# Even layers of a diffusion backbone step in two token units, the second half a stage behind the first

**Trace summary.** One profiled execution on the slowest core, in us unless ns is written; L12 is line 12 of the kernel. 1 busy time (PEld: TensorE's weight loads), 2 busy tenths in 40 slices (PEclk: granted clock), 3 DMA queues, 4 the chain that ended last, 5 costly groups with the idle time before them and its releaser, 6 DMA issues.

```text
span 2216.1 us, 26382 instructions; the slowest of 8 cores (2192.4 to 2216.1 us)
## 1 busy us (share of the span) xinstructions
PE 1964.6 (89%) x11280; PEld 957.0 (43%) x11280; DVE 1103.8 (50%) x1620; ACT 798.7 (36%) x1234; POOL 176.1 (8%) x218
## 2 busy tenths in 40 slices
PE   1466989999999999999984489999999998999997
PEld 0132444444454544444431144444444554444446
DVE  0478665531247465321377876653223747542226
ACT  1576344330025443310137844533101445332014
POOL 0000130000000310000000003100000022000000
PEclk9777989999999999999997789999999999999998
DMA  9742224545341026554140112365643302332212
GB/s 196 143 84 52 39 38 77 104 87 114 77 140 56 1 49 121 97 106 85 38 86 0 19 22 39 54 124 89 112 82 112 99 22 39 58 57 46 50 29 106
DMA packets 26124, 163.35 MB, mean 74 GB/s; under 512 B 2940, under 2 KB 5524, under 8 KB 9112
## 3 DMA queue, kind: packets, MB, share of 16 engines
q0 software_dynamic: 18432, 131.34, 33.1%
q1 hardware_dynamic: 7576, 30.33, 3.8%
HBM read 286.63 MB, written 6.34 MB: 132 GB/s over the span
## 4 chain that ended last, share of the span: by engine, by line
PE 75%; DVE 12%; DMA 5%; ACT 5%; issue 3%; another core or an unknown queue 0%; SPq 0%; ACTq 0%; DVEq 0%
PE pb L655 74%; DVE XS L966 4%; DVE BIG L974 2%; DMA XS<-xin 2%; ACT BIG L828 2%; DVE BIG L1092 2%; DVE XS L974 1%; DMA RING<-ffn_w 1%; PE pb L792 1%; ACT BIG L831 1%; DMA RING<-w_ada 1%; DVE BIG L966 1%; ACT HB L828 1%; DVE XS L971 0%; ACT L828 0%
## 5 line engine op out<-in xcount | busy, mean ns | idle before, releaser
L655 PE MATMUL pb<-HB,RING 128*128 128x512 bf16 x3648 | 839.7, 392 | 38.9 <-ACT HB L828 13.0
L655 PE MATMUL pb<-BIG,RING 128*128 128x512 bf16 (+1 forms) x3968 | 862.3, 375 | 7.9 <-ACT BIG L831 7.6
L655 PEld LDWEIGHTS pb<-HB,RING 128*128 128x128 bf16 x3648 | 363.4, 101 | 492.3 <-issue 59.8
L655 PEld LDWEIGHTS pb<-BIG,RING 128*128 128x128 bf16 x3968 | 382.8, 99 | 424.2 <-ACT BIG L831 10.4
L974 DVE SCALAR_TENSOR_TENSOR BIG<-pb,BIG 128x512 bf16<-128x512 f32 x384 | 265.4, 691 | 350.5 <-ACT BIG L828 350.1
L828 ACT ACTIVATE BIG<-pb 128x512 bf16<-128x512 f32 (+1 forms) x432 | 256.2, 596 | 501.9 <-PE pb L655 470.2
L974 DVE SCALAR_TENSOR_TENSOR XS<-pb,MOD,XS 128x512 f32<-128x512 f32 (+1 forms) x196 | 144.2, 739 | 561.7 <-PE pb L655 561.4
L828 ACT ACTIVATE HB<-XS 128x512 bf16<-128x512 f32 (+1 forms) x196 | 121.7, 621 | 697.3 <-DVE XS L974 697.2
L966 DVE TENSOR_TENSOR XS<-XS,pb 128x1024 f32<-128x1024 f32 (+1 forms) x200 | 232.4, 1174 | 10.4 <-PE pb L792 7.5
L655 PE MATMUL pb<-BIG 128*128 128x512 bf16 (+4 forms) x568 | 123.3, 359 | 103.9 <-ACT BIG L831 94.3
L828 ACT ACTIVATE HB<-XS,B2T,G2T 128x512 bf16<-128x512 f32 x168 | 127.0, 803 | 50.5 <-DVE XS L966 50.5
(11 more groups left out here) (76 smaller groups left out, 829.7 us busy)
## 6 DMA issues: line engine op xcount, KB each, us to landing
RING<-ffn_w POOLq DMA_DIRECT2D x64, 1024.0 KB, 8.4
RING<-w_ada POOLq DMA_DIRECT2D x48, 1024.0 KB, 12.9
RING<-w_in_ab POOLq DMA_DIRECT2D x8, 1024.0 KB, 9.3
BIG<-pd SPq DMA_DIRECT2D x4, 2048.0 KB, 10.7
BIG<-w_out_c SPq DMA_DIRECT2D x4, 2048.0 KB, 8.5
XS<-xin SPq DMA_DIRECT2D x8, 768.0 KB, 49.4
RING<-w_out_ab POOLq DMA_DIRECT2D x4, 1024.0 KB, 8.1
yout<-XS SPq DMA_DIRECT2D x8, 512.0 KB, 2.8
```

What stands on the lines that cost most here:

```text
L655: return q.run(e.matmul(out, lhsT=lhsT, rhs=rhs, start=start, stop=stop, **kw))
```

**Timings so far.**

- median of 3 runs: 2225.27 us (2218.71 to 2379.66)
- profiled execution, its own time: 2217.69 us
- its span, slowest core: 2216.1 us (cores: 2192.4 to 2216.1)
- TensorE busy: 1964.6 us, 89%
- VectorE busy: 1103.8 us, 50%
- ScalarE busy: 798.7 us, 36%
- chain that ended last: PE 75%, DVE 12%, DMA 5%, ACT 5%

**Computes.**

```python
for l in range(DEPTH):
    sh1, sc1, g1, sh2, sc2, g2 = ada_mod(cond, w_ada[l], b_ada[l])     # silu(cond) @ w_ada + b
    h = x * (1 + sc1) + sh1
    if l % 2 == 0:
        xa, ga, ub, vb = jnp.split(h @ w_in_ab[j], 4, axis=-1)
        ya = lru_mixer(xa, ga, ...)   # conv of width 4, r and i gates, one scan per direction, * gelu(ga)
        yb = sgu_mixer(ub, vb, ...)   # gelu(u) * (128x128 position mix of layer_norm(gelu(v)))
        mix = jnp.concatenate([ya, yb], axis=-1) @ w_out_ab[j]
    else:
        mix = fourier_mixer(h) @ w_out_c[j]
    x = layer_norm(DEEPNORM_ALPHA * x + g1 * mix, ...)
    h = x * (1 + sc2) + sh2
    f = jnp.square(jax.nn.relu(h @ ffn_w1[l])) @ ffn_w2[l]
    x = layer_norm(DEEPNORM_ALPHA * x + g2 * f, ...)
```

**Patch.** The tokens of an even layer form two units: blocks 0 and 1, and block 2. `BIG` is split in two areas, one for each unit, so that the hidden activations of blocks 0 and 1 can be written while block 2 is still in its mixers. The first unit's recurrence in layer 2 has the w2 groups of layer 1's block 2 between its steps (`filler`); in layer 0 it has `w_ada`. The second unit's recurrence, gating mixer and output projection have w1 groups of blocks 0 and 1 between their steps (`more`). Block 2's w1 comes last, and reloads six of the eight w1 tiles; `w_in_ab` and `w_out_ab` are loaded once per unit, and in layer 1 six tiles of `ffn_w2` twice. The ring gives out the slot that was released first, and x is loaded in two parts. The scan of each direction is one instruction per unit.

```diff
+BLOCKS = ((0, 1), (2,))
     def ring(self):
-        i = self.slot
-        while i in self.busy:
-            i = (i + 1) % NSLOT
-        self.slot = (i + 1) % NSLOT
+        open_ = [i for i in range(NSLOT) if self.tenant[i] is None or self.tenant[i].at is not None]
+        i = min(open_, key=lambda i_: self.tenant[i_].at if self.tenant[i_] else -1)
...
+    def ada(l, nb):
+        t = o.load("w_ada", l, nb)
+        o.step("ada", l, nb, t, o.bank("mod0", l, nb))
+        o.release(t, "ada", l, nb)
...
+    def lru(l, u, txa, tga):
...
+        for p in range(5):
+            # gr of p
+            yield "g", p
+            # rst, scan of p-1, exp of p, xa of p+1, fin and hsum of p-1, amin of p
+            yield "n", p
+            # gi of p, conv of p+1
+            yield "c", p
+            # ga of p-1
+            yield "i", p
+            # xcb of p+1, asq, asqrt, gx of p
+            yield "q", p
+            # u of p
+            yield "u", p
...
+    def even_layer(l, tiles, filler):
...
+        for at, p in lru(l, 0, *tiles):
...
+            if l and (at == "u" or (at == "i" and p in (0, 1))):
+                next(filler, None)
...
+        for _ in sgu_mix(l, 0, tu):
+            drive(background, 2)
...
+        for b in BLOCKS[0]:
+            for dc in oproj(l, b):
+            # txa, tga = loads of w_in_ab 0 and 1 for the second unit
+        agen = ada_gen(l + 1)
+        def w1_stream():
+            queue = [(0, 0), (1, 0), (0, 1), (1, 1)] + [(fq, b) for fq in range(2, 8) for b in BLOCKS[0]]
+            nxt = []
+            for fq, b in queue:
+                for fl in range(4):
+                    w1_group(l, fq, b, fl)
+                    if fl == 3 and b == 1 and fq < 6:
+                        o.release(w1t[fq], "w1", l, fq * 4 + 3, 1)
+                        if fq < 2:
+                            w1t[fq + 2] = o.load("ffn_w1", l, fq + 2)
+                        else:
+                            next(agen)
+                            nxt.append(fq + 2)
+                    elif fl == 3 and b == 0 and nxt:
+                        f = nxt.pop(0)
+                        w1t[f] = o.load("ffn_w1", l, f)
+                    yield
...
+        for at, p in lru(l, 1, txa, tga):
+            more({"x": 2, "c": 2, "g": 1, "n": 2, "i": 1, "q": 1, "u": 1}[at] if p < 4 else 1)
...
+        for _ in gv:
+            more(1)
...
+        for _ in sgu_mix(l, 1, tu):
+            more(1)
...
+        for dc in oproj(l, 2):
...
+            more(1)
+        kept = (6, 7)
+        for _ in w:
+            drive(background, 2)
+        again = {fq: o.load("ffn_w1", l, fq) for fq in (0, 1)}
+        while background:
+            drive(background)
+        for fq in kept + tuple(range(6)):
+            w1t[fq] = again.get(fq, w1t[fq])
+            for fl in range(4):
+                w1_group(l, fq, 2, fl)
...
```

More of the change, by code:

```diff
@@ L43 @@
 WD = (512, 512, 512, 256, 256)
+BLOCKS = ((0, 1), (2,))
+TILES = (range(0, 8), range(8, 12))
+LAST = (1, 2)
 def blk(b):
@@ L51, in whole, with unit @@
     return min(b, 2)
+def unit(b):
+    return 0 if b < 2 else 1
 class Tile:
@@ L110, in load, with release @@
         return t
[L113 to L125, removed]
+    def release(self, tile, *end):
+        tile.end = end
+        tile.at = len(self.steps)
 def drive(gens, n=1):
@@ L141, in work_order, with norm_later, need, trickle @@
     pend = []
+    zq = []
     stat = {}
     background = []
-    pre = {}
     wout = {}
[L146 to L150, removed]
+    w1t = {}
+    unfinished = set()
+    def norm_later(li, b):
+        unfinished.add((li, b))
+        background.append(ln_parts(li, b))
+    def need(li, b):
+        while (li, b) in unfinished:
+            drive(background)
+    def trickle(n, only=None):
+        for s in [s for s in xq if only is None or unit(s[1]) == only][:n]:
+            xq.remove(s)
             o.step("x", *s)
             xdone.add(s)
+    def ada(l, nb):
+        t = o.load("w_ada", l, nb)
+        o.step("ada", l, nb, t, o.bank("mod0", l, nb))
+        o.release(t, "ada", l, nb)
     def ada_gen(l):
         for nb in range(12):
-            t = o.load("w_ada", l, nb)
-            o.step("ada", l, nb, t, o.bank("mod0", l, nb))
-            t.end = ("ada", l, nb)
+            ada(l, nb)
             yield
-    def z_step(li, b, dc):
+    def z_step(li, b, n, dcs, bk, pool):
         if li:
-            assert (li - 1, whole(b), dc) in xdone
-        pend.append((li, b, dc))
+            assert (li - 1, whole(b), dcs[n]) in xdone, (li, b, dcs[n])
+        o.step("z", li, b, n, dcs, bk, pool)
+        o.free(bk)
+        pend.append((li, b, n, dcs))
+    def flush_z():
+        while zq:
+            z_step(*zq.pop(0))
     def sums(keep=0):
         while len(pend) > keep:
[L168 to L172, removed]
+            li, b, n, dcs = pend.pop(0)
+            if n == 0:
+                stat[b] = o.bank("lnv", li, 4 if li == 7 and b == 2 else b, hold=True)
+            o.step("sum", li, b, n, dcs, stat[whole(b)])
     def ln_parts(li, b):
@@ L199, in ln_parts @@
                 xq.append((li, b, k0 + 1))
[L201 to L205, removed]
+        unfinished.discard((li, b))
+    natural = tuple(range(KC))
     def oproj(l, b):
@@ L210, in oproj @@
             t = wout[l][dc // 4]
-            o.step("op", l, b, dc, t, o.bank("z", li, b, dc))
-            t.end = ("op", l, b, dc)
-            z_step(li, b, dc)
+            bk = o.bank("z", li, b, dc, hold=True)
+            o.step("op", l, b, dc, t, bk)
+            z_step(li, b, dc, natural, bk, True)
             sums(3)
             drive(background, 1 if dc < 4 else 2)
-            yield
-        background.append(ln_parts(li, b))
-    def even_pre(l, nq=4):
-        j = l // 2
[L221 to L239, removed]
-        trickle(len(xq))
[L241 to L336, removed]
@@ new lines, in oproj, with w1_group, w2_group, xa @@
+            yield dc
+        norm_later(li, b)
+    def w1_group(l, fq, b, fl):
+        need(2 * l, b)
+        o.step("w1", l, fq, b, fl, w1t[fq], o.bank("w1.hid", l, fq * 4 + fl, b))
+    def w2_group(l, dcs, n, b, t, late=False, pool=False):
+        li = 2 * l + 1
+        bk = o.bank("z", li, b, dcs[n], hold=True)
+        o.step("w2", l, dcs[n], b, t, bk)
+        zq.append((li, b, n, dcs, bk, pool))
+        if not late:
+            flush_z()
+            sums(3)
+    def lru(l, u, txa, tga):
+        bs = BLOCKS[u]
+        def xa(c4):
+            for b in bs:
+                o.step("xa", l, c4, b, txa, o.bank("xa.copy", l, c4, b))
+            if c4 == 3:
+                o.release(txa, "xa", l, 3, bs[-1])
+        def conv(c4):
+            if u == 0:
+                o.step("edge", l, u, c4)
+            for k in range(4):
+                o.step("conv", l, u, c4, k)
+        o.step("xap0", l, u)
+        for b in bs:
+            need(2 * l - 1, b)
+        xa(0)
+        yield "x", -1
+        conv(0)
+        o.step("xcb", l, u, 0)
+        yield "c", -1
+        for p in range(5):
+            gates = []
+            if p < 4:
+                for d in range(2):
+                    for b in bs:
+                        bk = o.bank("exp", l, p, d, b, hold=True)
+                        o.step("gr", l, p, d, b, bk)
+                        gates.append((d, b, bk))
+            yield "g", p
+            if p:
+                for d in range(2):
+                    o.step("rst", l, u, p - 1, d)
+                    o.step("scan", l, u, p - 1, d)
+            for d, b, bk in gates:
+                o.step("exp", l, p, d, b, bk)
+                o.free(bk)
+            if p < 3:
+                xa(p + 1)
+            if p:
+                for d in range(2):
+                    o.step("fin", l, u, p - 1, d)
+                o.step("hsum", l, u, p - 1)
+            if p < 4:
+                for d in range(2):
+                    o.step("amin", l, u, p, d)
+            yield "n", p
+            if p < 4:
+                for d in range(2):
+                    for b in bs:
+                        o.step("gi", l, p, d, b, o.bank("gi.tanh", l, p, d, b))
+            if p < 3:
+                conv(p + 1)
+            yield "c", p
+            if p:
+                for b in bs:
+                    o.step("ga", l, p - 1, b, tga, o.bank("ya", l, p - 1, b))
+                if p == 4:
+                    o.release(tga, "ga", l, 3, bs[-1])
+            yield "i", p
+            if p < 3:
+                o.step("xcb", l, u, p + 1)
+            if p < 4:
+                for k in ("asq", "asqrt", "gx"):
+                    for d in range(2):
+                        o.step(k, l, u, p, d)
+            yield "q", p
+            if p < 4:
+                for d in range(2):
+                    o.step("u", l, u, p, d)
+            yield "u", p
@@ new lines, in sgu_v, with sgu_mix @@
+    def sgu_v(l, u, tile):
+        for t in TILES[u]:
```

(302 more changed lines are left out.)

466 lines of the change are left out of this document (245 added, 221 removed).

**Outcome.** The kernel now needs 4.6% more time.

| | before | after |
|---|---|---|
| the runs compared | 2218.71 to 2225.74 us | 2323.26 and 2328.18 us |
| median of 4 runs | 2225.51 us | 2357.83 us |
| ratio | | 1.0461, 95% interval 1.0410 to 1.0512 |
| profiled execution, its own time | 2217.69 us | 2323.26 us |
| its span | 2216.1 us | 2321.5 us |

The median after holds two executions in which one die ran slower, which the ratio leaves out. The kernel became 4.6% slower, about 103 us. The page after: span, slices, chain, one row of the costly groups, and the w_ada loads.

A forecast was written before the change was run, and what follows sets the result against it. The prediction took the recurrence's chain to bound the middle of the even layers and TensorE the rest. From 2225 us it subtracted 85 us of gain and added 50 us of losses: 2190 us, range 2130 to 2250 us.

The forecast's parts named there:

- the 50 us allowed: Sum of predicted losses in the even layers: 45 us of w_ada stalls beside w1 and 5 us of smaller waits.
- Bound by the recurrence's chain in the mixers: Middle of even layers: recurrence on ScalarE and VectorE sets the pace, TensorE idling 40 and 58 us in two stretches.
- Waits for w_ada beside w1, eight of about 8.4 us, 67 us: Beside w1, w_ada loads start only when a w1 tile is released; TensorE stalls eight times, about 67 us.
- ScalarE and VectorE catch up meanwhile, so I count 45 us: During the w_ada stalls beside w1, ScalarE and VectorE catch up, so about 67 us of stalls count as 45 us.
- the smaller waits: Waits for the last block's norm ahead of its w1 and for w_in_ab, 5 us.
- A gain of 85 us from filling the gaps: Even layers' recurrence: w2 groups 42 us and w1 some 15 in layer 2, w1 about 25 in layer 0, x halves.
- The strongest way to the other side: Stalls unabsorbed, 13 us each, 104 us; TensorE also stops on second unit's gates; near 2255 us; slower by over 2%: 0.19.

**Why the prediction was wrong.**

Forecast were 2190 us, with a range of 2130 to 2250 us; the kernel took 2323 to 2328 us, outside the range and on its slow side. The main cause is where w_ada's tiles (the weights of the next layer's modulation, 1 MB each) are loaded and worked off. Two things hang on it: in the w1 stream and at the end of w2, TensorE waits for a tile whose load could start only a moment before (95.5 us of waits, 74.5 of them beside w1), and to leave a ring slot for w_ada in the even layers' w2, that w2 was cut into five and three tiles. With w_ada's matmuls beside w1 four groups behind the load, w2 in four and four tiles with the other eight w_ada tiles in its first half, and nothing else changed, the kernel was faster than before, ratio 0.9896, where the changed kernel on the same chip had 1.0498. The forecast was a gain of 35 us and the spans lengthened by 105.5 us. By stages, these 140 us are about 66 us in the w2 of the even layers, 44 us of gain that was not there, and 38 us of waits beyond the 50 us allowed, less 7 us gained elsewhere.

- **Bound by the recurrence's chain in the mixers: right.** TensorE's waits on the recurrence's copy ahead of the gates were 92.9 us in the two mixer stages before. They were 17.3 us with w_ada's matmuls set behind their loads, by four w1 groups beside w1 and by two w2 groups at the end of w2. The deep valleys are gone.
- **Waits for w_ada beside w1, eight of about 8.4 us, 67 us: right in place and size.** They measured 7.2 to 11.0 us each, 74.5 us in all.
- **"ScalarE and VectorE catch up meanwhile, so I count 45 us": the first step that failed.** Nothing was made good, and the terms together (50 us with the smaller waits) came to about 88 us: the mixer stages took 1152.9 us as changed and 1064.7 us with w_ada's matmuls set behind their loads in both places. With that done beside w1 alone, four groups behind the load, these waits fell from 74.5 to 7.2 us and the two mixer stages shrank by 79.7 us, more than the waits themselves. TensorE's waits on ScalarE from layer 0's w1 stream on stayed at 14.0 us, and those for the norm in layer 2 grew by 3.2 us. Within one wait of 10.7 us the two engines found 4.9 and 2.7 us of work, and 40 matmuls behind it, the first 6.2 us of them at half the clock, took 11.3 instead of 8.8 us. The Trainium skill, TensorE: Matmul & The Clock Gate, Part 1, says of the array that "the default state is throttled, and activity releases the throttle"; the trace agrees, with a granted clock of 1.00 before the wait, 0.63 in it and 0.51 in the 6.2 us behind it.
- **The w2 stages of the even layers were left out of the sum altogether, the largest miss.** They grew by 65.6 us, more than the mixer stages (47.0 us). In layer 0, 10.5 us are waits for three w_ada tiles that follow each other through a single free slot; loading them two groups ahead brought the stage from 219.1 to 205.0 us. Going back to four and four tiles, with the repair beside w1 kept and all w_ada tiles in the first four, brought it to 191.4 us. With three tiles in the last part, 5.3 us of waits on ScalarE for the norm, 3.3 us on its statistics and a clock of 0.95 had remained; with four there were 1.4 us of waits and a clock of 0.98. The likely reason is that three groups of 7.07 us are too short to cover a norm that four had covered, together with the places of the norm's steps and of three w_ada tiles, which that edit moved too; the shares were not separated. About 4 us are the matmuls of four more w_ada tiles. The whole diff showed this (a split of five, and a w_ada step behind each w2 group); I read the even layers' w2 as unchanged.
- **A gain of 85 us from filling the gaps: about twice what there was.** With w_ada's matmuls set behind their loads in both places, the mixer stages took 1064.7 us against 1105.9 us before, 41 us less, and some 9 us of that are ten w_ada tiles of 0.94 us that moved to other stages. I took every filled gap as time saved. But 75.6 us fewer waits on the recurrence's copy came with 16.8 us more on norms, at w1's first groups, which now stand closer behind the norm that they read (in layer 0 at 258 to 267 us and at 419 to 428 us); the forecast had put 5 us for the waits on the last block's norm and on w_in_ab. In layer 0 there were new waits too: 8.6 us for the gating weights and 8.6 us for the sums of w_ada. Running the second unit's mixers without w1 between their steps cost 44 us, up to 33.4 us of which may be waits for small loads that w1 had covered.
- **The strongest way to the other side**, waits of 13 us that nothing absorbs, ending near 2255 us, had the right mechanism and a time 70 us too low, mainly because it too looked at the mixer stages alone. Its own size was off: the waits were 7.2 to 11.0 us each, 74.5 and not 104 us, and it kept the gain of 85 us.

With the loads set ahead of their use in both places, and w2 still in five and three tiles, the kernel stood level with the one before (ratio 1.0034); with w2 in four and four it was 1% faster (ratio 0.9896, 95% interval 0.9811 to 0.9982). So the runs account for the whole slowdown.

**What to carry to other kernels.**

When work is spread as filler through a new place, follow each filler's load through the buffers: a tile whose load waits for the slot that the step just before it releases is not filler but a full transfer time in the middle of the stream. Split load and use, with at least a transfer time between them (here 8 to 11 us; four w1 groups still left waits of 0.8 to 2.5 us). Then check every other stage where the buffers were divided anew for its sake: here the share of w2 that hid a norm shrank from 28 to 21 us, and putting the old order back gave 17 us in layer 0's w2 stage, as much as repairing the waits there (14 us). Count a filled gap as gain only after asking which wait ends next behind it, and count an idle stretch on TensorE with the slow matmuls that follow.

**What the runs showed of the hardware.**

A TensorE wait of 10.7 us cost 13.2 us, for the granted clock was 0.51 in the 6.2 us of dense matmuls behind it. A 1 MB ring load, issued 5.6 us behind another one, took 10.4 us from its issue to the first matmul on it, with DMA busy to 0.80 in that stretch. Reloading w1, w2 and the projections (163.85 MB instead of 131.34 MB on that queue) cost little that shows: TensorE waited 0.5 us for ffn_w in the whole changed kernel, and 8.0 us before, while its waits for w_in_ab grew from 8.6 to 16.3 us.
